# First gate steps between the quarters of the first gather, the expert choice in all groups at once, and two more weight pieces loaded ahead

**Trace summary.** One profiled execution on the slowest core, in us unless ns is written; L12 is line 12 of the kernel. 1 busy time (PEld: TensorE's weight loads), 2 busy tenths in 40 slices (PEclk: granted clock), 3 DMA queues, 4 the chain that ended last, 5 costly groups with the idle time before them and its releaser, 6 DMA issues.

```text
span 1658.7 us, 18160 instructions
## 1 busy us (share of the span) xinstructions
PE 1350.8 (81%) x7027; PEld 734.8 (44%) x7027; DVE 669.7 (40%) x979; ACT 366.9 (22%) x661; POOL 36.0 (2%) x73
## 2 busy tenths in 40 slices
PE   4989999999999999886777677678677678686777
PEld 1558898888887777732112122122122122122111
DVE  2436899999898999630010010010010011011101
ACT  2224455456564344311001001001001001001000
POOL 2001003000000000000000000000000000000000
PEclk9999999999999999989898998998998888899889
DMA  9997997566679889979999999999999999999998
GB/s 351 398 380 260 362 352 245 197 226 225 219 259 346 326 323 326 394 313 426 425 424 425 424 424 421 425 425 424 425 424 417 426 425 419 426 424 425 424 413 307
DMA packets 134979, 609.41 MB, mean 367 GB/s; under 512 B 18664, under 2 KB 18664, under 8 KB 87276
## 3 DMA queue, kind: packets, MB, share of 16 engines
q1 hardware_dynamic: 126280, 603.66, 91.5%
q10 hardware_dynamic: 8616, 4.58, 0.9%
HBM read 606.08 MB, written 2.10 MB: 367 GB/s over the span
## 4 chain that ended last, share of the span: by engine, by line
PE 44%; DMA 39%; DVE 8%; issue 4%; ACT 3%; SPq 2%; ACTq 0%; DVEq 0%
DMA arena<-in_w_gate_up 19%; DMA arena<-in_w_up 10%; PE bank L1019 9%; DMA arena<-in_w_ada 8%; PE bank L628 5%; PE bank L630 5%; PE bank L629 5%; PE bank L1050 4%; PE bank L967 3%; PE bank L1068 3%; DVE arena L1517 3%; DVE w_lo L1505 2%; DMA arena<-in_w_down 2%; SPq L453 2%; PE bank L680 1%
## 5 line engine op out<-in xcount | busy, mean ns | idle before, releaser
L1019 PE MATMUL bank<-arena 128*32 128x512 f32 x2048 | 388.1, 701 | 177.5 <-DMA arena<-in_w_gate_up 100.5
L1019 PEld LDWEIGHTS bank<-arena 128*32 128x32 f32 x2048 | 85.1, 124 | 470.8 <-DMA arena<-in_w_gate_up 175.9
L628 PE MATMUL bank<-w_hi,hT_hi 128*128 128x512 f32 (+2 forms) x768 | 284.3, 370 | 11.0 <-DVE arena L1859 4.7
L630 PE MATMUL bank<-w_lo,hT_hi 128*128 128x512 f32 (+2 forms) x768 | 275.5, 359 | 0.0
L629 PE MATMUL bank<-w_hi,hT_lo 128*128 128x512 f32 (+2 forms) x768 | 275.2, 358 | 0.0
L1161 ACT ACTIVATE w_hi<-arena 128x1024 fp32r<-128x1024 f32 (+2 forms) x192 | 180.2, 947 | 216.8 <-PE bank L630 207.9
L1505 DVE TENSOR_TENSOR w_lo<-arena,w_hi 128x1024 fp32r<-128x1024 f32 (+2 forms) x192 | 206.4, 1081 | 18.9 <-ACT w_hi L1161 17.8
L1050 PE MATMUL bank<-arena 128*32 128x512 f32 x896 | 148.0, 698 | 42.4 <-DMA arena<-in_w_down 36.3
L1517 DVE SCALAR_TENSOR_TENSOR arena<-arena,cond 128x1024 f32<-128x1024 f32 x128 | 163.6, 1278 | 12.5 <-DMA arena<-in_w_ada 12.5
L628 PEld LDWEIGHTS bank<-w_hi,hT_hi 128*128 128x128 f32 x768 | 144.5, 188 | 36.5 <-DVE w_lo L1505 16.2
L630 PEld LDWEIGHTS bank<-w_lo,hT_hi 128*128 128x128 f32 x768 | 144.3, 188 | 12.8
(11 more groups left out here) (217 smaller groups left out, 970.8 us busy)
## 6 DMA issues: line engine op xcount, KB each, us to landing
arena<-in_w_gate_up SPq DMA_DIRECT2D x128, 1024.0 KB, 20.1
arena<-in_w_up SPq DMA_DIRECT2D x128, 1024.0 KB, 21.0
arena<-in_w_down SPq DMA_DIRECT2D x128, 1024.0 KB, 19.4
arena<-in_w_ada SPq DMA_DIRECT2D x128, 512.0 KB, 5.9
arena<-in_w_in SPq DMA_DIRECT2D x48, 768.0 KB, 4.6
arena<-in_w_ada SPq DMA_DIRECT2D x32, 1024.0 KB, 9.8
arena<-in_w_in SPq DMA_DIRECT2D x24, 752.0 KB, 6.5
arena<-in_w_out SPq DMA_DIRECT2D x16, 1024.0 KB, 6.8
```

Of the source, the lines that this page charges most:

```text
L628: nc.tensor.matmul(out, hi, w_hi[:, s, cols_], start=start, stop=False)
L630: return nc.tensor.matmul(out, hi, w_lo[:, s, cols_], start=False, stop=stop)
L1019: mm = nc.tensor.matmul(bank[b][e * CAP:(e + 1) * CAP, :], hG[:, 4 * c_ + j, o:o + CAP], slot[:, j * FE:(j + 1) * FE], start=(c_ == 0 and ...
```

**Timings so far.**

| | before |
|---|---|
| time, median of 3 runs | 1663.95 us (1662.79 to 1664.96) |
| the profiled execution: its own time, its span | 1660.46 us, 1658.7 us |
| TensorE (PE) busy | 1350.8 us, 81% of the span |
| VectorE (DVE) busy | 669.7 us, 40% |
| ScalarE (ACT) busy | 366.9 us, 22% |
| transfers | 609.41 MB, mean 367 GB/s |
| queue of the weights (q1), share of 16 engines' span | 91.5% |
| chain that ended last: TensorE, transfers, VectorE | 44%, 39%, 8% |

**Reference program.**

```python
def hier_moe(h, w_group, b_group, w_expert, b_expert, w_gate_up, w_up, w_down):
    B, S, D = h.shape
    hf = h.reshape(B * S, D)
    g_logits = (hf @ w_group) + b_group
    g_prob = jax.nn.softmax(g_logits, axis=-1)
    g_idx = jnp.argmax(g_logits, axis=-1)
    p_g = jnp.take_along_axis(g_prob, g_idx[:, None], axis=1)[:, 0]
    e_logits = ((hf @ w_expert) + b_expert).reshape(-1, N_GROUPS, EXPERTS_PER_GROUP)
    e_sel = jnp.take_along_axis(e_logits, g_idx[:, None, None], axis=1)[:, 0]
    e_prob = jax.nn.softmax(e_sel, axis=-1)
    top_p, top_i = lax.top_k(e_prob, 2)
    top_p = top_p / jnp.sum(top_p, axis=-1, keepdims=True)
    local = jnp.sum(jax.nn.one_hot(top_i, 8) * top_p[..., None], axis=1)
    comb = (jax.nn.one_hot(g_idx, 4)[:, :, None] * (p_g[:, None] * local)[:, None, :])
    out = jnp.zeros_like(hf)
    for g in range(N_GROUPS):
        a = jnp.einsum('nd,edf->nef', hf, w_gate_up[g])
        u = jnp.einsum('nd,edf->nef', hf, w_up[g])
        act = jax.nn.silu(a) * u * comb[:, g, :, None]
        out = out + jnp.einsum('nef,efd->nd', act, w_down[g])
    return out.reshape(B, S, D)
```

**Change tried.** The expert choice is computed for all four groups at once, next to the choice of the group, and the one-hot of the group is applied at the end. The one-hot matrix of the first gather is scaled token tile by token tile. Each quarter of the first gather gets its own buffer, and the gate steps 0 and 1 are placed between the later quarters, steps 2 and 3 behind them. ScalarE and VectorE each take half of every transposed quarter. The two last sums of the modulation's products come earlier on VectorE, the routing weights later. `EXTRA` rises from 3 to 5: the fourth piece of step 3 and the first piece of step 4 have slots of their own, and one of them is issued before the pieces of step 2. The second half of the routine of a group is turned so that the up steps of the following set come at its end. The core of the diff:

```diff
+        rt_e = rel_top[:, :, :].rearrange("p t s -> p (t s)").rearrange("p (i t g e) -> p i t g e", t=NT, g=NG, e=EPG)
+        rt_g = score[:, 1, :].rearrange("p (i t g) -> p i t g", t=NT, g=NG)
...
-        hG = part(at["hT"] + KC * SEQ, KC * GCOLS).rearrange("p (k s) -> p k s", k=KC)
+        hG = [[part(at["hT"] + (KC + o) * SEQ, 4 * P).rearrange("p (j s) -> p j s", j=4) for o in offsets]
+              for offsets in ((0, 2, 12, 14), (4, 6, 8, 10))]
...
+        FIRST_T = (((4, 0), (6, 0)), ((7, 0), (0, 0)), ((1, 0), (2, 0)), ((3, 0), (0, 2 * P)))
...
+        first_parts = (act_e, act_t, act_o, tmp)
+        EXTRA = 5
+        extra_slot = [part(at["hT"], SLOT), part(at["hT"] + SLOT, SLOT), part(at["ada_ring"], SLOT),
+                      part(at["hT"] + (KC + 4) * SEQ, SLOT), ada_a]
...
+            def load_extra(x):
+
+                sp.dma_start(extra_slot[x].rearrange("p (j f) -> p j f", j=4),
+                             gate_v[:, x, 3, :, :] if x < QE else up_v[:, 0, 0, :, :]).then_inc(extra_landed[x], 16)
...
+            sp.wait_ge(split_used, CREDIT + K_MOE - 4)
+            load_extra(3)
             sp.wait_ge(split_used, CREDIT + K_MOE)
             for e in range(QE):
                 load_piece(0, 2, e)
-            for e in range(EXTRA):
-                if e == 0:
-                    sp.wait_ge(logit_bank, 2)
-                elif e == 2:
-                    sp.wait_ge(ada_used, CREDIT + 4 * ADA_SECTION)
-                sp.dma_start(extra_slot[e].rearrange("p (j f) -> p j f", j=4), gate_v[:, e, 3, :, :]
-                             ).then_inc(extra_landed[e], 16)
-            for s in range(ROWS, STEPS):
-                for e in range(EXTRA if s == ROWS else 0, QE):
+            sp.wait_ge(x1_ok, 8)
+            load_extra(4)
+            sp.wait_ge(logit_bank, 2)
+            load_extra(0)
+            load_extra(1)
+            sp.wait_ge(ada_used, CREDIT + 4 * ADA_SECTION)
+            load_extra(2)
+            for s in range(ROWS + 1, STEPS):
+                for e in range(1 if s == ROWS + 1 else 0, QE):
                     sp.wait_ge(piece_used, QE * (s - ROWS) + e + 1)
                     load_piece(0, s, e)
...
                 def rows(q):
                     for t in range(NT):
+                        if q == 0:
+                            pe.wait_ge(g_hot, t + 1)
                         mm = nc.tensor.matmul(bank[q][:, :], hot_s[:, t, 0:P], x1[:, t, q * 512:(q + 1) * 512],
                                               start=(t == 0), stop=(t == NT - 1))
                     mm.then_inc(g_bank, 1)
 
                 def rows_transposed(q):
 
-                    pe.wait_ge(g_rows, q + 1)
+                    pe.wait_ge(g_rows, max(2, q + 1) if q else 1)
                     for j in range(4):
-                        out = bank[4 + q] if q < 3 or j < 2 else bank[0]
-                        mm = nc.tensor.transpose(out[:, j * P:(j + 1) * P], chunk_cols(y_sb, q, j), ident[:, :])
+                        b, o = FIRST_T[q][j // 2]
+                        mm = nc.tensor.transpose(bank[b][:, o + j % 2 * P:o + (j % 2 + 1) * P],
+                                                 chunk_cols(first_parts[q], 0, j), ident[:, :])
                     mm.then_inc(g_tr, 1)
 
-                pe.wait_ge(g_hot, 2)
+                def gate_step(c_):
+
+                    pe.wait_ge(g_raw, c_ + 1)
+                    pe.wait_ge(g_half, c_ + 1)
+                    columns_step(0, 0, 0, 4, c_, True)
+
                 rows(0)
                 rows(1)
                 rows_transposed(0)
                 rows(2)
                 rows_transposed(1)
+                gate_step(0)
                 rows(3)
                 rows_transposed(2)
+                gate_step(1)
                 rows_transposed(3)
-                pe.wait_ge(g_half, 1)
+                gate_step(2)
+                gate_step(3)
...
+            def columns_step(m, i, s0, b, c_, extra):
+
+                s = s0 + c_
+                for j in range(4):
+                    for e in range(QE):
+                        x = {ROWS: e, ROWS + 1: EXTRA - 1 if e == 0 else None}.get(s) if extra else None
+                        if j == 0 and x is not None:
+                            pe.wait_ge(extra_landed[x], 16)
+                            pe.sem_inc(piece_landed[s % ROWS][e], 16)
+                        elif j == 0:
+                            wait_piece(m, s, e)
+                        slot = extra_slot[x] if x is not None else piece_slot[s % ROWS][:, e, :]
+                        mm = nc.tensor.matmul(bank[b][e * CAP:(e + 1) * CAP, :], hG[i][c_][:, j, e * CAP:(e + 1) * CAP],
+                                              slot[:, j * FE:(j + 1) * FE],
+                                              start=(c_ == 0 and j == 0), stop=(c_ == 3 and j == 3))
+                        if j == 3:
+                            mm.then_inc(piece_used, 1)
...
-                up(m, 0)
...
                     hot_transposed(n + 1)
+                    up(m + 2, 0)
...
             def moe_pass(ps):
                 if isinstance(ps, int):
                     gather_first()
-                else:
-                    gather_rows(ps * NQ, ps * NG, 0)
-                pe.wait_ge(g_raw, ps * (4 * NQ) + 4)
-                gate(ps * NQ, 0)
-                if isinstance(ps, int):
                     pe.wait_ge(ada_used, CREDIT + 4 * ADA_SECTION)
                     reduce_to_rows(ada_b, [(q, q) for q in range(4)])
                     pe.wait_ge(ada_done, 3)
+                else:
+                    gather_rows(ps * NQ, ps * NG, 0)
+                    pe.wait_ge(g_raw, ps * (4 * NQ) + 4)
+                    gate(ps * NQ, 0)
                 hot_transposed(ps * NG)
+                if isinstance(ps, int):
+                    up(0, 0, True)
+                else:
+                    up(ps * NQ, 0)
...
             def take_first():
 
                 for q in range(4):
                     act.wait_ge(g_tr, q + 1)
-                    for j in range(4 if q < 3 else 2):
+                    b, o = FIRST_T[q][0]
+                    for j in range(2):
                         k = 4 * q + j
-                        ins = nc.scalar.activation(hG[:, k, 0:P], bank[4 + q][:, j * P:(j + 1) * P], ACT.Identity,
-                                                   scale=cols[:, C_A2, k:k + 1], bias=cols[:, C_S2, k:k + 1])
-                    ins.then_inc(g_raw if q < 3 else g_half, 1)
+                        ins = nc.scalar.activation(hG[0][q][:, j, :], bank[b][:, o + j * P:o + (j + 1) * P],
+                                                   ACT.Identity, scale=cols[:, C_A2, k:k + 1],
+                                                   bias=cols[:, C_S2, k:k + 1])
+                    ins.then_inc(g_raw, 1)
...
-            def first_max(src, w, m, key, km, hot_out):
-
-                do(v_.tensor_reduce(m, src, AX, ALU.max))
-                do(v_.tensor_tensor(key, src, wide(m, w), ALU.is_equal))
-                do(v_.tensor_tensor(key, key, row(firstw, w), ALU.mult))
-                do(v_.tensor_reduce(km, key, AX, ALU.max))
-                return v_.tensor_tensor(hot_out, key, wide(km, w), ALU.is_equal)
...
-            first_max(gl, NG, r(0, 1), r(1, NG), r(2, 1), onehot[:, :, :]).then_inc(onehot_ok, 1)
-            v_.tensor_tensor(r(3, NG), gl, wide(r(0, 1), NG), ALU.subtract).then_inc(r_sub, 1)
-            ve.wait_ge(onehot_ok, 1)
-
-            for t in range(NT):
-                add(v_.tensor_tensor(esel[:, t, :].rearrange("p (g e) -> p g e", g=NG),
-                                     lg[:, t, NG:].rearrange("p (g e) -> p g e", g=NG),
-                                     onehot[:, t, :].unsqueeze(2).broadcast_to([P, NG, EPG]), ALU.mult))
+            es = lg[:, :, NG:].rearrange("p t (g e) -> p t g e", g=NG)
+
+
+            add(v_.tensor_reduce(g_(0), es, AX, ALU.max))
+            beside(v_.tensor_reduce(rt_g[:, 1, :, 0:1], gl, AX, ALU.max))
+            beside(v_.tensor_tensor(e_(0), es, over_e(g_(0)), ALU.is_equal))
+            beside(v_.tensor_tensor(g_(2), gl, over_g(1), ALU.is_equal))
+            beside(v_.tensor_tensor(e_(0), e_(0), first_e, ALU.mult))
+            beside(v_.tensor_tensor(g_(2), g_(2), first_g, ALU.mult))
+            beside(v_.tensor_reduce(g_(5), e_(0), AX, ALU.max))
+            beside(v_.tensor_reduce(rt_g[:, 6, :, 0:1], g_(2), AX, ALU.max))
+            beside(v_.tensor_tensor(e_(1), e_(0), over_e(g_(5)), ALU.is_equal))
+            beside(v_.tensor_tensor(onehot[:, :, :], g_(2), over_g(6), ALU.is_equal))
+            do(v_.scalar_tensor_tensor(out=e_(2), in0=e_(1), scalar=-3.0e38, in1=es, op0=ALU.mult, op1=ALU.add))
+            add(v_.tensor_reduce(g_(7), e_(2), AX, ALU.max))
+            v_.tensor_tensor(g_(3), gl, over_g(1), ALU.subtract).then_inc(r_sub, 1)
             wait()
-            for t in range(NT):
```

(159 more changed lines are left out.)

**Forecast.** The prediction took expert-weight transfer at 424 GB/s to bound the kernel from about 730 us. The eighteenth piece moving from 730.1 to 723.5 us, perhaps 0.5 us more, gained 6.1 to 6.6 us: 1657.8 us, between 1654.5 and 1661.5.

**Outcome.** Change in run time: -0.25%.

The new kernel took 1657.88 us (median of 8 runs, 1656.34 to 1660.44), the kernel before 1663.0 us in the 8 runs beside it (1660.4 to 1664.96). The ratio is 0.9975, 95% interval 0.9964 to 0.9985. That is faster by 2.5 to 6.0 us, or by 0.15% to 0.36%, clear of zero but not wholly above the 0.2% that the forecast named.

What follows compares the result with a forecast made beforehand.

Steps and rivals of the forecast that it cites:

- the 0.2% that the forecast named: Bound for the whole kernel's time: faster by over 0.2% had chance 0.84, within 0.2% 0.12, slower 0.04.
- The stream bounds the kernel: From about 730 us to the end, expert-weight transfer at 424 GB/s bounds; an earlier stream without a hole carries its gain through.
- Two more pieces in flight: At the hole, the eighteenth piece instead of the seventeenth waits for gate step 1; one piece takes 2.5 us.
- The choice saves 0.9 us: Choice of experts on VectorE from 701.27 us: thirteen steps, about 3.6 us, instead of some 21, saving 0.9 us.
- the tile-by-tile scaling of the one-hot matrix 0.7 us: Before the first gather: scaling group by group lets TensorE start another 0.7 us sooner, at about 706.4 instead of 708.05 us.
- Gate step 1 ends at 723.5 us: TensorE's gather, transposes and two gate steps summed from about 706.4 us to 723.5 us, perhaps 0.5 us more for switching.
- the stall at each hand-over: Interleaved chain stalls between TensorE, VectorE and ScalarE, half clock: step 1 ends near 729 us, time 1663 us; no separate chance.
- About 5 us of the hole stay: In the weight stream, eight pieces after 697 us last until about 718 us, leaving an estimated 5 us of hole.
- the forecast 6.1 to 6.6 us: Gain at the eighteenth piece: 730.1 us before against 723.5 us, perhaps 0.5 us more, carried by the stream to the end.

Runs made afterwards that it cites:

- the later pair: The new kernel once more, unchanged, beside the kernel before: 1657.66 us (8 runs), ratio 0.9975 (0.9962 to 0.9988).

**Why the prediction was right.**

The main cause of the gain: the expert weights, whose transfer bounds the kernel from about 730 us to its end at 424 GB/s, come back earlier after a hole in their stream, in which TensorE gathers the rows of the first experts and every slot for weights is full. The hole ends with the issue of the eighteenth 1 MB piece. Counted from the issue that follows the second routing logits, that is after 22.6 us instead of 29.1 us, 6.5 us earlier, in the first trace of the new kernel, and 5.4 us earlier in its second; this stretch is the distance of the lines below. The kernel before is counted as if its eighteenth piece were issued 2.47 us, one piece's transfer, behind its seventeenth. With three pieces loaded ahead instead of five, all gate steps behind the gather, the old choice of experts, and the transposed quarters scaled by ScalarE with gate step 0 waiting for all of them, the kernel took 1661.4 us, ratio 1.0 to the kernel before (0.9988 to 1.0013). It kept the buffers of their own, the later routing weights and the turned second half of the routine of a group, and its time shows no gain from them.

- *The stream bounds the kernel, so the gain of the stage reaches the end.* Right within the scatter. From the end of the distance to the end of the span eight traces of seven kernels took 927.7 to 930.2 us, though the distance went from 22.6 to 29.4 us.
- *Two more pieces in flight move what ends the hole on by one piece, 2.5 us.* Right: with three pieces ahead instead of five the distance was 3.1 us longer, 0.7 us of it TensorE's clock. The prediction said that the piece which ends the hole was freed by the first product of gate step 1. That was a misreading without effect on the sum: the expert's last product frees it, at the end of the step (727.62 us, and the step ends near 727.5 us).
- *The choice saves 0.9 us and the tile-by-tile scaling of the one-hot matrix 0.7 us.* Nearly right, 1.6 us forecast and 1.85 us measured. The choice gave more, 1.2 us: from the logits' issue to the first rank product 3.68 us instead of 4.90 us; the scaling gave 0.6 us. With the old choice put back alone the distance was 1.6 us longer before the gather began, but the time, 1657.02 us beside 1662.02 us, was not; so this share rests on the traces.
- *Gate step 1 ends at 723.5 us.* Right in the first trace. The transpose behind it starts at 728.38 us, which less the 4.9 us by which this whole trace ran later is 723.5 us. In the second trace of the same kernel the same point is at 724.6 us, since the gather's first two quarters took 6.13 us instead of 5.00 us; the forecast had put 5.2 us, as in the trace before. To meet 723.5 us so closely was luck. The clock was at half speed while the gather began, in the new kernel as before, and back to 1.00 before the gate steps; the stall at each hand-over that would have eaten the gain didn't come. Switches cost little: 3.64 us a gate step for 3.49 us.
- *About 5 us of the hole stay.* Right, 5.1 us of idle transfers by the DMA shares of the first trace.
- *What the prediction didn't separate.* It took the sum of TensorE's work and left the source of the saving open. The interleaving, which names the change, is its smallest part: with all gate steps behind the gather only 0.74 us were lost. The wait for the last quarter's scaling counted for more, 1.25 to 1.3 us: with the scaling back on ScalarE and gate step 0 waiting for all quarters, gate step 0 started 1.88 us after the last transpose instead of 0.67 us. So the 6.5 us are 2.5 us pieces, 1.85 us choice and scaling of the one-hot matrix, 1.3 us quarters taken by two engines and waited for one by one, 0.7 us interleaving, and 0.2 us clock. Each share is read from one trace of one kernel.
- *The size.* The distance fell by 6.5 us, within the forecast 6.1 to 6.6 us, in one trace and by 5.4 us in the other. That 1657.8 us was forecast and 1657.88 us measured is partly luck. The forecast took its gain off 1663.95 us, the median of three runs; the eight runs beside the new kernel gave 1663.0 us, from which the same gain leads to 1656.4 to 1656.9 us. The medians lie 5.1 us apart, and 4.9 us in the later pair (1662.53 and 1657.66 us); by the intervals the gain is 2.0 to 6.3 us. The traces agree once the stages ahead are left out, which scatter by 6 us (second logits at 700.0 to 706.1 us in eight traces, kernels with and without the early load on both sides): from the second logits to the end the kernel before took 957.7 us and the new one 952.8 and 953.5 us, 4.9 and 4.2 us less. So a part of what the stage gained was lost behind it. In the first trace that is the half clock in the last products (1.7 us); in the second there were two stretches of 50 us with 416 and 406 GB/s. Whether the new kernel brings such losses with it or they were chance stays open.

**What to carry to other kernels.**

Where a transfer stream bounds everything behind a stage, count the stage by the instruction that frees the first slot after the hole: work ahead of it counts (here to within the 2.5 us by which the rest of the kernel scattered), and one more slot is worth one piece's transfer time (2.5 us here). Before reordering products on a full engine, look at what that engine waits for before the first of them; here waiting for one quarter instead of four, together with halving the scaling, gave more than the interleaving. Two traces of kernels that differ by 0.3% must be laid on a common point in the stage, since the spans say nothing: both were 1658.7 us. And when a forecast hits the time, look whether its starting point held too.

**What the runs showed of the hardware that was not expected.**

- TensorE's granted clock moved two executions of the same kernel apart by nearly as much as the whole change is worth (5.1 us): second logits at 705.89 and 702.04 us, with a granted clock of 0.50 (1.2 GHz) from 100 to 110 us in the first and 1.00 in the second, although TensorE was busy for all of it in both. Ahead of the fall TensorE had been busy for only 0.06 us from 97 to 99 us; the kernel before had such a pause too (0.01 us busy from 96 to 98 us) and kept 1.00.
- The gather's first two quarters took 5.00 to 6.13 us in the eight traces, with a granted clock of 0.50 as they began, after TensorE had been idle for some 5 us of the choice but for five short products. The same kernel showed both ends. A shorter choice did not keep the clock up: 5.00, 5.69, 5.92 and 6.13 us with the new one, 5.18, 5.31, 5.77 and 5.79 us with the old one. The Trainium skill, page "TensorE: Matmul & The Clock Gate", section "What's actually happening", has the same two speeds, an idle state at 1.2 GHz and a busy one at 2.4 GHz; the granted clock here agrees.
- On VectorE an instruction on 64 elements that depends on the one before starts 0.26 us after it (708.76, 709.02, 709.28 us). Where it waits only for the one before that, the starts lie 0.12 to 0.14 us apart (706.19, 706.33, 706.45 us), so it starts before the first one's 0.22 us are over. Two independent chains, one beside the other, therefore cost little more than the longer alone. The Trainium skill, page "VectorE: DVE Perf Modes", section "The DRAIN you can't avoid", says that the next instruction starts when the pipeline is empty, but an instruction that isn't held starts earlier; the starts 0.12 to 0.14 us apart agree with the latter. It also reports eight copies that took as long with a semaphore after each as with one after the last. For instructions this short the wait for the one just before did cost, 0.26 us instead of 0.12 to 0.14 us, and here the measurement decides.
